# Another order of VectorE's, ScalarE's and GpSimd's work at four places of a decoder step on eight cores

## What was changed

Six edits, all of them of order:

1. VectorE, front: `norm_lat(2)` and `take(0)` stand ahead of `norm_lat(7)` and `norm_lat(0)`; `EVICTED` follows.
2. ScalarE, round 4: `root_heads` of the fourth tile (the new tokens) stands between the two query copies of `copy_heads` instead of at the round's end.
3. ScalarE, round 6: `spread_new_queries` stands behind `copy_turned` and `root_heads`.
4. VectorE, round 6: `deviations(3)` stands ahead of `low_turned` and `norm_heads`.
5. GpSimd: s_krsq also waits until VectorE has finished the last `norm_heads`.
6. ScalarE, first page: the s_krT copy stands ahead of `copy_heads` of the last tile; s_krT gets another place in SBUF, in exchange with s_ss.

```diff
-EVICTED = (5, 7, 0, 2, 3, 4, 1, 6, 8)
+EVICTED = (5, 2, 7, 0, 3, 4, 1, 6, 8)
...
-    s_sq, s_krT, s_rope = s_r("s_sq", [P, 2, 2 * KV]), s_r("s_krT", [P, 2, P]), s_r("s_rope", [P, 2, GT * HQ])
+    s_sq, s_ss, s_rope = s_r("s_sq", [P, 2, 2 * KV]), s_r("s_ss", [P, NPAGE * H]), s_r("s_rope", [P, 2, GT * HQ])
...
             pool.wait_ge(S["proj"], T_UKT)
+            pool.wait_ge(S["norm"], NT)
             nc.gpsimd.tensor_tensor(s_krsq[:], kr_past[:], kr_past[:], ALU.mult).then_inc(S["s_krsq"], 1)
...
                 for n in turns_of(p):
                     _p, which, half = turns[n]
+                    if i == 0 and n == turns_of(p)[-1]:
+                        root_heads(AT_NEW)
...
+                if g + 1 < NT:
+                    copy_turned(g + 1)
+                if 0 <= g - 1 < NT and g - 1 != AT_NEW:
+                    root_heads(g - 1)
                 if g == AT_NEW + 3:
                     spread_new_queries()
-                if g + 1 < NT:
-                    copy_turned(g + 1)
-                if 0 <= g - 1 < NT:
-                    root_heads(g - 1)
...
-                if g == 0:
-                    copy_heads(NT - 1)
                 act.wait_ge(S["s_krt"], g + 1)
                 if g >= 2:
                     act.wait_ge(S["s_rope"], g - 1)
                 nc.scalar.activation(s_krT[:, g % 2, :], ps[:, 2, 0:P], ACT.Copy).then_inc(S["s_krc"], 1)
+                if g == 0:
+                    copy_heads(NT - 1)
...
+            norm_lat(2)
+            take(0)
             norm_lat(7)
             norm_lat(0)
-            take(0)
-            norm_lat(2)
...
+                if g - 3 == NGROUP - 1:
+                    deviations(g - 3)
                 if g + 1 < NT:
                     low_turned(g + 1)
                 if 0 <= g - 1 < NT:
                     norm_heads(g - 1)
-                if 0 <= g - 3 < NGROUP:
+                if 0 <= g - 3 < NGROUP - 1:
                     deviations(g - 3)
```

More of the change, by code:

```diff
@@ L198, in program @@
     s_ch = s_r("s_ch", [P, 2, 2, GT * P], F32R)
-    s_sq, s_krT, s_rope = s_r("s_sq", [P, 2, 2 * KV]), s_r("s_krT", [P, 2, P]), s_r("s_rope", [P, 2, GT * HQ])
-    s_cl, s_sum = s_r("s_cl", [P, 2, 2, GT * P], F32R), s_r("s_sum", [P, 2, GT * HQ])
+    s_sq, s_ss, s_rope = s_r("s_sq", [P, 2, 2 * KV]), s_r("s_ss", [P, NPAGE * H]), s_r("s_rope", [P, 2, GT * HQ])
+    s_cl, s_sum, s_krT = s_r("s_cl", [P, 2, 2, GT * P], F32R), s_r("s_sum", [P, 2, GT * HQ]), s_r("s_krT", [P, 2, P])
     s_krsq = s_r("s_krsq", [P, NPAGE, ROPE])
     mask = s_r("mask", [P, P * NK])
-    s_ss, s_var = s_r("s_ss", [P, NPAGE * H]), s_r("s_var", [P, NPAGE * H])
+    s_var = s_r("s_var", [P, NPAGE * H])
     s_sd, s_rinv = s_r("s_sd", [P, NPAGE * H]), s_r("s_rinv", [P, NPAGE * H])
```

## What the kernel has to compute

```python
proj = rms_norm(x) @ w_in                       # D_MODEL = 1024
u_pool, q_lat, c_kv, k_r, gate_logits = split(proj)
q    = rms_norm(rope(rms_norm(q_lat) @ w_uq))   # 8 heads of 64 + 32
c_kv, k_r = rms_norm(c_kv), rope(k_r)           # 256 latents, 32 rotary
k    = rms_norm(concat(c_kv @ w_uk, k_r))       # keys of every position
pool = (trailing means of u_pool over 2, 4, 8, 16 rows - u_pool) @ w_pool_map
att  = softmax(q @ k.T * SCALE + causal) @ (c_kv @ w_uv)
# sample: the keys are those of 32 cached pages of 128 rows, gathered by a page table
h    = x + (sigmoid(g_pool) * pool + sigmoid(g_att) * att) @ w_o
y    = h + relu(rms_norm(h) @ w_ff1) ** 2 @ w_ff2   # D_FF = 4096
```

## Baseline

| | us |
|---|---|
| median of 3 runs | 421.89 |
| lowest and highest of them | 402.99, 455.27 |
| the profiled execution | 400.9 |
| span of its slowest core (core 5) | 399.1 |
| spans of the 8 cores | 397.9 to 399.1 |
| busy on core 5: PE, PEld | 381.6 (96%), 352.8 (88%) |
| busy on core 5: DVE, ACT, POOL | 173.9, 144.4, 40.8 |

### Profiler output for the unedited kernel

The page is one execution under the profiler, slowest core; times in us unless marked ns, Lnnn a source line. Parts: engine busy times, 40 slices in busy tenths (PEclk is TensorE's granted clock), DMA queues, the critical chain, the costliest instruction groups (busy, mean ns, idle before and its releaser), DMA issues.

```text
span 399.1 us, 7127 instructions; the slowest of 8 cores (397.9 to 399.1 us)
## 1 busy us (share of the span) xinstructions
PE 381.6 (96%) x2865; PEld 352.8 (88%) x2865; DVE 173.9 (44%) x393; ACT 144.4 (36%) x293; POOL 40.8 (10%) x74
## 2 busy tenths in 40 slices
PE   2999999999897999999998999999999999999996
PEld 2999999868897999998675776899999999999996
DVE  1577676257556567666767475242200000000002
ACT  4666313247568565544764462012100000000000
POOL 0040125222624000010000000000000000000000
PEclk9999999999999999999999999999999999999999
DMA  7996199976432760000000000069799999999961
GB/s 173 310 318 191 53 282 310 322 279 202 124 93 67 203 223 2 0 2 2 1 0 2 0 2 0 0 207 296 230 294 286 279 292 273 293 284 289 284 181 56
DMA packets 20112, 66.87 MB, mean 168 GB/s; under 512 B 2480, under 2 KB 4048, under 8 KB 19952
## 3 DMA queue, kind: packets, MB, share of 16 engines
q1 hardware_dynamic: 18320, 60.97, 49.9%
q0 software_dynamic: 1760, 5.45, 4.9%
HBM read 65.59 MB, written 0.82 MB: 166 GB/s over the span
## 4 chain that ended last, share of the span: by engine, by line
PE 82%; DVE 7%; ACT 5%; issue 3%; DMA 1%; SPq 0%; DVEq 0%; ACTq 0%
PE ps L901 15%; PE ps L910 15%; PE ps L616 6%; PE ps L732 6%; PE ps L500 6%; PE ps L733 5%; PE ps L803 4%; PE ps L883 4%; PE ps L563 2%; PE ps L577 2%; PE ps L816 2%; PE ps L658 2%; PE ps L513 2%; DMA w_raw<-in_w_lat 1%; PE ps L755 1%
## 5 line engine op out<-in xcount | busy, mean ns | idle before, releaser
L901 PE MATMUL ps<-hg,ring 128*128 128x136 f32 x512 | 64.4, 279 | 0.0
L910 PE MATMUL ps<-z,ring 128*128 128x136 f32 x512 | 64.2, 279 | 0.0
L901 PEld LDWEIGHTS ps<-hg,ring 128*128 128x128 f32 x512 | 61.6, 190 | 0.0
L910 PEld LDWEIGHTS ps<-z,ring 128*128 128x128 f32 x512 | 61.5, 190 | 0.0
L1577 DVE SCALAR_TENSOR_TENSOR z<-ps,rstd_h 128x136 f32<-128x136 f32 x32 | 9.5, 300 | 100.3 <-PE ps L901 100.3
L1184 ACT ACTIVATE z<-z 128x136 f32<-128x136 f32 x32 | 10.0, 317 | 102.7 <-PE ps L910 101.3
L616 PE MATMUL ps<-xg,ring 128*128 128x136 f32 (+1 forms) x320 | 42.3, 286 | 0.8 <-DVE c_keys L1255 0.8
L616 PEld LDWEIGHTS ps<-xg,ring 128*128 128x128 f32 x320 | 40.3, 190 | 2.6 <-issue 2.0
L1138 ACT ACTIVATE s_sq<-ps 128x512 f32<-128x512 f32 x32 | 19.0, 598 | 26.9 <-PE ps L733 21.9
L803 PE MATMUL ps<-pT,c_keys 128*128 128x256 f32 (+1 forms) x128 | 24.6, 345 | 0.4 <-DVE pT L1459 0.4
L803 PEld LDWEIGHTS ps<-pT,c_keys 128*128 128x128 f32 x128 | 21.2, 190 | 3.5 <-issue 1.5
(11 more groups left out here) (243 smaller groups left out, 674.5 us busy)
## 6 DMA issues: line engine op xcount, KB each, us to landing
ring<-in_stream SPq DMA_DIRECT2D x95, 512.0 KB, 5.9
x_raw<-in_xT SPq DMA_DIRECT2D x7, 552.0 KB, 8.0
w_raw<-in_w_lat SPq DMA_DIRECT2D x8, 336.0 KB, 9.3
w_uq<-in_w_uq SPq DMA_DIRECT2D x1, 1152.0 KB, 12.9
x_own<-in_xT SPq DMA_DIRECT2D x1, 544.0 KB, 7.4
wq<-in_w_uk SPq DMA_DIRECT2D x1, 512.0 KB, 9.8
wpm<-in_w_pool_map SPq DMA_DIRECT2D x1, 512.0 KB, 15.2
mask<-in_mask SPq DMA_DIRECT2D x1, 512.0 KB, 4.4
```

The source lines that it names most:

```text
L901: last = nc.tensor.matmul(ps[:, 3 + f % 3, 0:TOK], slot(w1_tile(f))[:, k * P:(k + 1) * P], hg[:, k, :], start=k == 0, stop=k == KD - 1)
L910: last = nc.tensor.matmul(ps[:, j // 3, (j % 3) * TOK:(j % 3 + 1) * TOK], slot(w2_tile(f))[:, j * P:(j + 1) * P], z2[:, f % 2, :], start=f ...
```

## On the chip

Faster: a run takes 0.97% less time than it did.

The changed kernel takes **399.16 us** (median of 9 executions, 397.88 to 420.87), the kernel before beside it 402.8 (10, 401.95 to 455.27): ratio **0.9903, 95% interval 0.9887 to 0.9918**, which is some 3.9 us or 1% less and within the 2% that count as no change. In part of the executions of any of these kernels the cores of one die, or of both, are granted a mean TensorE clock of about 0.93 or less and take some 20 us more or longer (so the median of 421.89 at first), and here only executions, or cores, of one kind stand against each other: the ratios of e6, e9 and e10 compare executions with cores at 0.93 and give sizes for that kind alone, all others compare executions without, and e5, e7, e8 and e11 have no ratio, as no such pair ran (the 0.94 on record for e8 and e11 compares unlike ones).

What follows compares the result with a forecast made beforehand. TensorE, busy 96% of the span, was taken to bound the kernel, so only its waits could go. 0.24 - 0.2 + 1.23 + 1.27 = 2.54 us off the profiled 400.9 gave 398.4 us; range 396.9 to 420.

Steps and rivals of the forecast that it cites:

- Bound by TensorE, a page that starts earlier ends earlier: Whole kernel: TensorE is busy 96% of the span, only its waits can go, and gains before 130 us are kept.
- Rival 3: Prompt attention or last stretch: the gain is swallowed later by VectorE, ScalarE or the weight stream, 400.9 us stays; chance 0.06.
- Front, 0.24: Front's projections: most of the 0.75 us wait moves to the second projection, which waits for tile 1; gain 0.24 us.
- Round 4, -0.2: Fourth tile's heads: the early root pushes cTh back, and norm_heads stands behind cTl, which waits for cTh; loss 0.2 us.
- Round 6, +1.23: Pooled map: earlier pooling differences and later small copies let it follow the first key matmul by 1.48; gain 1.23 us.
- Rival 2: Pooled map: ScalarE's moved copies outrun their 0.5 us cover and make a new wait, 399.5 us; chance 0.12.
- GpSimd and the first page, +1.27: First page: GpSimd's wait frees the turn, s_krT comes earlier, and s_cl is late next; gain 1.27 us together.
- Rival 1: Last norm_heads: GpSimd's edit does not shorten its product, so the turn keeps its wait, 399.0 us; chance 0.12.
- Rival 4: First page: GpSimd's squares hold VectorE's fold, both run longer, the page starts late and the clock falls, 401.4 us; chance 0.04.
- The scale: Whole time: gains were taken from the profiled 400.9 us; three runs 2.1, 21.0 and 54.4 us above it stayed unexplained.
- The upper end of 420: Top of the range: the forecast carried over by the median of the three runs shown gives 419.4 us.

Runs made afterwards that it cites:

- e6: Kernel before, with two unread 128x512 products on TensorE ahead of the turn of the first pages: ratio 1.002 to the kernel before.
- e9: Kernel before, with GpSimd's squares s_krsq in two halves, only the second waiting for the last norm_heads: ratio 0.9948 to the kernel before.
- e10: Kernel before, with one unread 128x512 product on TensorE ahead of the turn of the first pages: ratio 0.9977 to the kernel before.
- e5: Changed kernel without GpSimd's added wait for the last norm_heads: 400.34 us in the one comparable execution, no ratio.
- e7: Changed kernel with the fourth tile's root back at its round's end: median span 395.7 us on cores without a clock fall, no ratio.
- e8: Changed kernel with round 4's norm_heads ahead of cTl and the front's tile 1 ahead of tiles 3 and 4: median span 394.0 us, no ratio.
- e11: The kernel of e8 run again: five of six executions took 396.2 to 398.0 us, median span 393.9 us, no ratio.
- e4: Kernel before, with the front's new order on VectorE alone: ratio 1.0009 to the kernel before.
- e2: Kernel before, with the two round 6 edits alone (ScalarE's spread_new_queries later, VectorE's last pooling differences first): ratio 0.9962 to the kernel before.
- e1: Kernel before, with only GpSimd's added wait for the last norm_heads ahead of s_krsq: ratio 0.9935 to the kernel before.
- e3: Kernel before, with only the s_krT copy ahead of the last tile's kT and s_krT's other SBUF place: ratio 0.9964 to the kernel before.

## Afterwards

### Why the prediction was right or wrong

The forecast of 398.4 stands 0.8 below the measured 399.16, in its range and in its class. That it is so near is in part luck: its base of 400.9 lies 1.9 below the 402.8 that the kernel before takes, its gain of 2.54 lies 1.4 below the measured 3.9, and the two partly cancel. The steps one by one:

- *Bound by TensorE, a page that starts earlier ends earlier:* held. 2.5 us out of the stretch, 2.5 out of the spans at full clock (398.5 to 396.0). Rival 3 is out.
- *Front, 0.24:* the mechanism held, the wait moved to c_sm. The size was 0.12, by e4 and by the next turned latents (5.65 in place of 5.77). The second projection began 54.86 - 51.56 = 3.30 behind the turned latents, as worked out (55.63 - 52.34 = 3.29). Its old start was put too late: 16 more products in a row add about 4.80 - 2.45 = 2.35, not 2.40. The rest, about 0.06 by this estimate, was lost behind the new stop. That stop is 0.64 and not 0.5, because the first projection began 0.21 behind the turned latents, where 0.38 was reckoned.
- *Round 4, -0.2:* held in sign and cause; 0.12 by e7, the wait from 0.6 to 0.74. The root took its 0.22, but cTh came only 0.13 later behind the round's first key product (1.41 in place of 1.28).
- *Round 6, +1.23:* 1.24 by e2, and 1.48 from key matmul to pooled map as worked out. Rival 2 is out: the moved copies were through 0.98 ahead of the keys, not 0.5, and nothing ran past it.
- *GpSimd and the first page, +1.27:* what is left of the stretch's 2.55 with the other three is 2.55 - 0.12 + 0.12 - 1.24 = 1.31; by e1 and e3 apart it is 0.81 + 0.58 = 1.39. From turn to first page it took 3.20, worked out 128.45 - 125.31 = 3.14, with s_cl as the last to come. Rival 1 is out. Rival 4's first half exists (`fold` in e9), but in the changed kernel `fold` came 0.04 ahead of the squares, 0.04 to 0.05 on all eight cores.
- *The scale:* this is the step that failed. "From the profiled execution's 400.9 us" took an execution in which one core had a short fall of the clock for the kernel itself; the 23 executions beside e1 have a median of 402.6 and 2 to 6 such cores each. The row was there, and the prediction counted it only as a price of rival 4, not as a price that the kernel before pays already and that the change takes away. Missing from the sum is this term: 1.8 us by e1 (2.6 in the time less 0.8 in the stretch), 1.4 in the whole change, 1.1 by e10. The prediction called the scale its open point, but put nothing for it into the gain. The upper end of 420, carried over from the median of the three times shown, bought nothing.

Open: why the fall meets some cores and not others. The cores differ from execution to execution, with the same program and the same wait; e4's profiled execution has the wait of 0.8 at the turn on its slowest core, and no core of it has the fall. Where it falls, it does so at different points: on core 0 of e2 inside the stop (0.90 from 123.5 to 124.0, the turn began at 124.29), on core 0 of before some 0.6 us behind it (1.00 until 125.5, the turn began at 124.91). The Trainium skill ("TensorE: Matmul & The Clock Gate", Part 1) says that the clock is set by how busy TensorE was recently, over a window that runs freely, and that one kernel differs from run to run by where it meets that window; the scatter over cores and points agrees with it, and no run here shows more.

### What to carry to other kernels

Look at the granted clock on every core, not on the one with the cleanest trace: where the slowest of eight sets the time, a wait that lets the clock fall on a few cores costs more than it lasts, and filling it with a useless product can pay (one did in e10, the two of e6 did not). Measure an edit by the distance between two fixed instructions around it; that told 0.1 us here, where the whole time told 1. A result made earlier helps only if the one who waits for it is next in its own queue: in e7 the early root cost 0.12 us.

### What was not expected of the hardware

One stop of 0.7 to 0.8 us, behind 16 products of 128x16 and 16 of 96x8, was enough for a fall of the clock on 87 of 216 cores. On core 0 of the trace of before it went to 0.50, the level of 1.2 GHz, for about 3 us (0.88, 0.50 and 0.77 in three stretches of 2 us). Cores with a short fall ended 1.1 us later than those without, cores with a long one 2.3; long ones came only where a second stop followed the first. The second stop alone, 1.32 in e1, made no fall on 48 cores. With one product of 128x512 (1.13 us, in two instructions) in the place of the first stop none of the six cores counted in e10 had the fall.
